# Two decoder layers on eight cores: gates in the next segment's mixing stage, norm rows written in the down projection, tiles of 384, 384 and 272, and GpSimd adding up squares

## The diff under test

- The tiles of the second segment are 384, 384 and 272 columns; the last holds 256 positions and the 16 sample tokens. The prompt segment keeps two of 512.
- The gate steps of pass n move into pass n + 1. Of the eight chunks, five stand between the first projections and the convolution, the others among the projections of the mixing stage. The last pass keeps its gates at the end (`tail_line`). The gates' norm rows go to a buffer of their own (`NP`) and are written while the next pass's first projections run.
- The next pass's norm rows (`xn`) are written in the first steps of the down projection, and its roots are taken at the end of the up projection.
- For the norm of the MLP and the next pass's norm GpSimd adds the squares of the chunks (`accumulate`); TensorE then makes a single matmul per tile (`ss`). The gates' norm and the last norm are summed as before.
- The window sums start behind the projections of their group, and the window means stand ahead of the convolution. The state products of the sample tokens (`history`) move to the up projection ahead of their pass.
- On SP's queue the mask, block and tap data come ahead of x; x for the second segment stands behind the first exchange through memory. In the first pass VectorE builds two of three convolution matrices before the first norm rows.
- GpSimd runs the whole list of steps: a weight load is issued at the step that frees its slot, in order with adds and window sums.

The core of the diff:

```diff
-    [Tile(2, 1024, 512, 0, False, 0), Tile(4, 2048, NS_TOK, 1024, True, 2), Tile(3, 1536, 512, 512, False, 1)],
+    [Tile(2, 1024, 384, 0, False, 0), Tile(3, 1408, 384, 384, False, 1), Tile(4, 1792, 272, 768, True, 2)],
...
+def mlp_line(n):
...
+            line.at(i).append(("sq", kind, n, m, t))
+            if kind == "mlp":
+                line.at(i).append(("acc", kind, n, m, t))
+                if k == 8:
+                    line.at(i + 10).append(("ss", kind, n, m, t))
+                    line.at(i + 11).append(("root", kind, n, m, t))
+            else:
+                line.at(i + 2).append(("ss", kind, n, m, t))
+                if k == 8:
+                    line.at(i + 2).append(("root", kind, n, m, t))
...
+    spread = [(c, t) for t in norm_tiles(n) for c in range(8)]
+    for k, (c, t) in enumerate(spread):
+        i = ups[len(tiles) * 7 + len(tiles) * 16 * k // len(spread)]
+        line.at(i).append(("sq", "nx", n, c, t))
+        line.at(i).append(("acc", "nx", n, c, t))
+    for t in norm_tiles(n):
+        line.at(down0 - 1 - len(tiles)).append(("ss", "nx", n, 7, t))
+    for t in norm_tiles(n):
+        line.at(down0 - 1).append(("root", "nx", n, 7, t))
+    for k, (c, t) in enumerate(spread):
+        line.at(down0 + (k // 2 if n < LAST else 3 * k)).append(("xn" if n < LAST else "fo", "nx", n, c, t))
...
+def mix_line(n, held):
...
+        front = each("u", 1) + one("win", 1) + one("past") + each("a", 0) + each("a", 1) + each("a", 2) + each("u", 0) + one("win", 0)
...
+        nple = [("nple", "", n - 1, c, t) for t in tiles_of(n - 1) for c in range(8)]
+        out = front[:1] + held + spaced(front[1:], nple, group=2) + one("wm", 1)
+        out += ple(range(0, 3)) + one("wm", 0) + ple(range(3, 5))
+    for g in range(6):
+        out += one("conv", g)
+        if g >= 2:
+            out += one("lnsum", g - 2)
...
+    out += ple([5])
+    for j in range(3):
+        out += one("nrm", j)
+    out += one("silu", 0) + each("cb", 0) + one("taps", 0) + each("cbm", 0)
+    out += one("gated", 0) + [("c", "", n, 1, tiles[0])] + one("silu", 1) + [("c", "", n, 1, t) for t in tiles[1:]] + one("gated", 1)
+    out += one("silu", 2) + ple([6])
...
+    out += each("c", 2) + [("pool", "", n, i, t) for i in range(2) for t in tiles] + ple([7])
+    out += each("cb", 2) + one("taps", 2) + each("cbm", 2)
...
+        def accumulate(kind, n, c, t):
...
+            if k == 1:
+                pool.wait_ge("sq", kind, n, self.acc_first[(kind, n, t.idx)], t.idx)
+            else:
+                pool.wait_ge("acc", kind, n, self.acc_prev[(kind, n, t.idx)], t.idx)
+            pool.wait_ge("sq", kind, n, c, t.idx)
+            out = acc if k < 7 else sq if kind == "mlp" else self.NXB[:, t.lo:t.lo + t.w]
+            nc.gpsimd.tensor_tensor(out, acc, sq, op=ALU.add).then_inc(*M.inc("acc", kind, n, c, t.idx))
...
+        for at, (what, kind, n, m, t) in enumerate(STEPS):
+            if what == "win":
+                windows(n, m)
+            elif what == "acc":
+                accumulate(kind, n, m, t)
+            for i in ready.get(at, []):
+                load(i)
```

In `sums`, for those two norms:

```diff
+                pe.wait_ge("acc", kind, n, self.acc_end[(kind, n, t.idx)], t.idx)
...
+                nc.tensor.matmul(pb[:, 0:t.w], self.ONB[:], sq, start=True, stop=True).then_inc(*M.inc("ss", kind, n, t.idx))
```

and on SP's queue:

```diff
         nc.sync.dma_start(out=self.PRM[:], in_=self.prm).then_inc(*M.dma("prm_in"))
-        load_x(SEG_TILES[0][0])
-        sp.wait_ge("x_in7", 0)
-        nc.sync.dma_start(out=self.WT, in_=self.wt[0]).then_inc(*M.dma("wt_in", 0))
-        load_x(SEG_TILES[0][1])
         nc.sync.dma_start(out=self.BKF[:], in_=self.blk).then_inc(*M.dma("blk_in"))
         nc.sync.dma_start(out=self.MSK[:], in_=self.msk).then_inc(*M.dma("blk_in"))
-        sp.wait_ge("x_in_t1")
-        for t in SEG_TILES[1]:
-            load_x(t)
...
+        nc.sync.dma_start(out=self.WT, in_=self.wt[0]).then_inc(*M.dma("wt_in", 0))
+        load_x(SEG_TILES[0][0])
+        load_x(SEG_TILES[0][1])
...
             for j in range(3):
                 shuffle(n, j)
+            if n == 0:
+                for t in SEG_TILES[1]:
+                    load_x(t)
```

More of the change, by code:

```diff
@@ L75, in pass_steps @@
         main += [("lo", m, t), ("hi", m, t)]
-    main += phase_order("ple", 8, tiles, r_head=PLE_HEAD, s_tail=2 if n == LAST else 0)
-    after = [[] for _ in main]
-    tail, last = [], []
-    def later(i, lag):
-        while lag and i < len(main):
-            i += 1
-            if i < len(main) and not main[i][2].samp:
-                lag -= 1
-        return after[i] if i < len(main) else tail
-    norm_of = {"out": ("mlp", 0, 2), "hi": ("ple", 0, 1), "ple": ("fin", 1, 2)}
-    seen = {}
@@ L90, in pass_steps @@
-    for i, (ph, m, t) in enumerate(main):
-        if ph in norm_of and (ph != "ple" or n == LAST):
-            kind, a, b = norm_of[ph]
-            seen[(kind, t.idx)] = seen.get((kind, t.idx), 0) + 1
-            done = seen[(kind, t.idx)] == 8
-            if not t.samp or done:
-                later(i, a).append(("sq", kind, m, t))
-                place = later(i, b)
-                place.append(("sum", kind, m, t))
-                if done and kind == "fin":
-                    last += [("norm", kind, m, t)] + [("fo", kind, c, t) for c in range(1 if t.samp else 8)]
-                elif done:
-                    place.append(("norm", kind, m, t))
@@ L103, in pass_steps @@
-    nx = [(c, t) for t in norm_tiles(n) for c in (range(1) if t.samp else range(8))]
-    ups = [i for i, (ph, m, t) in enumerate(main) if ph == "up" and not t.samp and m >= 8]
-    for (c, t), i in zip(nx, ups):
-        after[i].append(("sq", "nx", c, t))
-        later(i, 2).append(("sum", "nx", c, t))
-        if t.samp:
-            later(i, 2).append(("norm", "nx", c, t))
-    ends = max(i for i, s in enumerate(main) if s[0] == ("hi" if n < LAST else "up"))
-    after[ends] += [("norm", "nx", 0, t) for t in norm_tiles(n) if not t.samp]
@@ new lines, in mlp_line, with spaced @@
+    for k, (c, t) in enumerate(spread):
+        line.at(down0 + (k // 2 if n < LAST else 3 * k)).append(("xn" if n < LAST else "fo", "nx", n, c, t))
+    if PASSES[n][1] == 0:
+        for j in range(3):
+            line.at(ups[10 + 3 * j]).append(("hist", "", n + 1, j, None))
+        line.at(ups[19]).append(("hist", "", n + 1, 3, None))
+    return line
+def spaced(main, extra, every=1, start=0, group=1):
+    out, k = [], 0
+    for i, s in enumerate(main):
+        out.append(s)
+        if i >= start and (i - start) % every == 0:
+            out += extra[k:k + group]
+            k += group
+    return out + extra[k:]
@@ new lines, in tail_line @@
+def tail_line(held):
+    n, tiles = LAST, tiles_of(LAST)
+    main = [("ple", "", n, m, t) for ph, m, t in phase_order("ple", 8, tiles, r_head=4, s_tail=4)]
+    line = Line(main)
+    seen = {}
+    done = []
+    for i, (_, _, _, m, t) in enumerate(main):
+        seen[t.idx] = k = seen.get(t.idx, 0) + 1
+        line.at(i).append(("sq", "fin", n, m, t))
+        line.at(i + 1).append(("ss", "fin", n, m, t))
+        if k == 8:
+            line.at(i + 1).append(("root", "fin", n, m, t))
+            line.at(i + 2).extend([("fo", "fin", n, c, t) for c in range(8)])
+    return held + line.steps() + line.tail
@@ L142, with schedule @@
+def schedule():
+    out, held = [], []
+    for n in range(LAST + 1):
+        out += mix_line(n, held)
+        line = mlp_line(n)
+        out += line.steps()
+        held = line.tail
+    return out + tail_line(held)
+STEPS = schedule()
 MIX_ORDER = [5, 6, 7, 3, 4, 0, 1, 2]
@@ L469, in mix_rows @@
         def mix_rows(n, t):
[L470 to L493 removed]
+            pe.wait_ge("n", "nx", n - 1, 7, t.idx)
@@ L642, in gate @@
-            groups = [(("pg", n, c, t.idx), ("sg_ple", n, c, t.idx), weight("w_pg", n, c)) for c in range(PLE_HEAD)]
-            if m == 0:
-                side_by_side(groups, rows, t.w, range(4), "first")
-            elif m == 1:
-                side_by_side(groups, rows, t.w, range(4, 8), "last")
-            else:
-                for c in range(PLE_HEAD):
-                    proj(c)
-        def step(n, what, kind, m, t):
-            if what == "sum":
+                pe.wait_ge("n", "ple", n, k, t.idx)
```

962 lines of the change are left out of this document (474 added, 488 removed).

## The program it belongs to

```
n = rms_norm(h, g_mix);  z = n @ w_in                     # 1024 x 2176
a_v, a_g, u_b, c_b, c_c, c_x = split(z)                   # 384, 384, 256, 384, 384, 384
out_a = silu(layer_norm(depthwise_conv31(a_v * sigmoid(a_g)) + bias))
out_b = (means over the last 2/4/8/16 positions of u_b, minus u_b) @ pool_w * pool_scale
out_c = c_b * depthwise_conv3(c_c * c_x)
h = h + concat(out_a, out_b, out_c) @ w_out               # 1024 x 1024
h = h + square(relu(rms_norm(h, g_mlp) @ w_up)) @ w_down  # 1024 x 4096 x 1024
h = h + sigmoid(rms_norm(h, g_ple) @ w_ple_gate) * (p @ w_ple_proj)   # 1024 x 1024, 256 x 1024
```

## Where the time went without the edit

| | us |
|---|---|
| median of three runs | 1769.27 |
| fastest and slowest run | 1767.66, 1770.34 |
| profiled execution, span of the slowest core (core 6) | 1769.9 |
| spans of the eight cores | 1759.6 to 1769.9 |

### Its profile

One profiled execution on the slowest core, in us unless ns is written; L12 is line 12 of the kernel. 1 busy time (PEld: TensorE's weight loads), 2 busy tenths in 40 slices (PEclk: granted clock), 3 DMA queues, 4 the chain that ended last, 5 costly groups with the idle time before them and its releaser, 6 DMA issues.

```text
span 1769.9 us, 25520 instructions; the slowest of 8 cores (1759.6 to 1769.9 us)
## 1 busy us (share of the span) xinstructions
PE 1587.1 (90%) x9006; PEld 756.5 (43%) x9006; DVE 760.1 (43%) x1312; ACT 565.3 (32%) x1073; POOL 283.1 (16%) x473
## 2 busy tenths in 40 slices
PE   4587999998997899999699799999899789999965
PEld 1253444443463444444246344444346344444422
DVE  2545333224656237321565533321466623332256
ACT  2234553002243543200324454300324354320033
POOL 1211111111131111111014111111113111111100
PEclk9789999998998999999799999999899899999988
DMA  7925446443644354544154555544364335645432
GB/s 171 181 51 96 71 72 84 72 72 48 125 74 73 54 78 60 84 72 72 27 93 67 96 72 71 84 72 72 48 120 68 73 55 77 83 61 113 79 84 97
DMA packets 115082, 142.75 MB, mean 81 GB/s; under 512 B 52272, under 2 KB 52944, under 8 KB 114896
## 3 DMA queue, kind: packets, MB, share of 16 engines
q0 software_dynamic: 58256, 106.08, 40.9%
q1 hardware_dynamic: 56704, 35.04, 7.5%
HBM read 232.13 MB, written 16.95 MB: 141 GB/s over the span
## 4 chain that ended last, share of the span: by engine, by line
PE 77%; DVE 11%; issue 4%; DMA 3%; ACT 3%; SPq 1%; DVEq 0%; ACTq 0%
PE pb L421 39%; PE pb L622 25%; PE pb L434 7%; PE pb L461 2%; DVE N L831 2%; PE pb L504 1%; PE pb L515 1%; DMA gd<-R 1%; DVE RS L1004 1%; DMA MSK<-msk 1%; DVE R L971 1%; DVE RS L1005 1%; DVE R L928 1%; DVE H L831 1%; DMA H<-xt 1%
## 5 line engine op out<-in xcount | busy, mean ns | idle before, releaser
L421 PE MATMUL pb<-N,WS 128*128 128x512 bf16 (+1 forms) x2880 | 525.1, 334 | 17.9 <-ACT R L785 10.3
L622 PE MATMUL pb<-R,WS 128*128 128x512 bf16 (+1 forms) x2560 | 465.4, 337 | 0.0
L421 PEld LDWEIGHTS pb<-N,WS 128*128 128x128 bf16 x2880 | 238.0, 98 | 286.5 <-issue 24.9
L421 PE MATMUL pb<-R,WS 128*128 128x512 bf16 (+1 forms) x1776 | 335.8, 342 | 22.1 <-DVE R L1008 8.6
L622 PEld LDWEIGHTS pb<-R,WS 128*128 128x128 bf16 x2560 | 212.8, 97 | 241.9 <-issue 1.5
L1079 DVE TENSOR_SCALAR pb<-pb 128x512 f32<-128x512 f32 (+1 forms) x320 | 182.6, 594 | 290.5 <-PE pb L421 267.3
L702 ACT ACTIVATE SQ<-H 128x512 bf16<-128x512 f32 x224 | 138.6, 622 | 453.1 <-DVE H L1089 430.4
L785 ACT ACTIVATE R<-pb 128x512 bf16<-128x512 f32 (+1 forms) x320 | 158.6, 513 | 278.7 <-DVE pb L1079 278.7
L421 PEld LDWEIGHTS pb<-R,WS 128*128 128x128 bf16 x1776 | 149.4, 100 | 196.2 <-issue 46.9
L1088 DVE TENSOR_TENSOR pb<-pb,RS 128x512 f32<-128x512 f32 x64 | 44.8, 699 | 337.4 <-PE pb L622 337.4
L1149 POOL DMA_DIRECT2D WS<-w_up x128 | 68.0, 532 | 450.0 <-PE pb L421 398.6
(11 more groups left out here) (136 smaller groups left out, 1005.5 us busy)
## 6 DMA issues: line engine op xcount, KB each, us to landing
WS<-w_up POOLq DMA_DIRECT2D x128, 256.0 KB, 4.0
WS<-w_down POOLq DMA_DIRECT2D x128, 256.0 KB, 4.8
WS<-w_in POOLq DMA_DIRECT2D x68, 256.0 KB, 5.9
H<-xt SPq DMA_DIRECT2D x32, 256.0 KB, 7.9
WS<-w_out POOLq DMA_DIRECT2D x32, 256.0 KB, 5.2
WS<-w_pg POOLq DMA_DIRECT2D x32, 256.0 KB, 4.6
yt<-H SPq DMA_DIRECT2D x2, 2048.0 KB, 10.0
yt<-H SPq DMA_DIRECT2D x16, 256.0 KB, 3.1
```

Of the source, the lines that this page charges most:

```text
L421: ins = nc.tensor.matmul(pb[:, 0:cols], self.WS[i % NSLOT][:, k0 + k, :], rhs(k), start=(at == 0), stop=(at == len(order) - 1))
L622: ins = nc.tensor.matmul(pb[:, 0:t.w], self.WS[i % NSLOT][:, k, :], self.HID[:, kq * 8 + k, t.lo:t.lo + t.w], start=(kq == 0 and k == 0), ...
```

## A guess before measuring

The prediction took TensorE to bound the kernel, by its matmul stream and about ten waits followed by slow running. Its terms summed to -168 us from 1769.9, giving 1602 us, range 1565 to 1660.

## On the chip

New time over old: 0.9149, so faster.

The changed kernel takes 1618.6 us (median of the three runs that the comparison uses), the kernel before 1768.5; the ratio is 0.9149, 95% interval 0.9129 to 0.9169. Forecast were 1602, between 1565 and 1660.

What follows compares the result with a forecast made beforehand.

Steps and rivals of the forecast that it cites:

- Tiles: Sample passes: a block of weights costs 0.442 us in the new tile widths instead of 0.457, -24 us over two passes.
- The rival by which narrow matmuls aren't cheaper: Sample passes: a block of weights costs as much in the new widths as in the old, 1626 us; chance 0.03.
- Squares: MLP norm and next segment's norm: GpSimd adds, 20 matmuls replace 128 on TensorE, -25 us.
- waits in the output projection: Output projection, four passes: TensorE's waits for squares go with the removed sum matmuls, -10 us.
- sample up projection: Up projection of sample segments: a 272-column last tile removes losses from banks freed late, -16 us over two passes.
- GpSimd: Output projection: GpSimd's adds may lag, holding up squares and the scaled rows queued behind them, +8 us.
- Gates at three hand-overs: Down projection to next pass: the next projection follows at once, leaving 5 us of loss for the three, -49 us.
- mixing: Mixing stages, four passes: four fifths of 50 us lost stay with gates moved in, -10 us.
- a rival for it: Mixing: gates between taps and products delay banks on VectorE, three passes lose 13 us more each, 1640 us; chance 0.18.
- Start: First pass: window sums and means begin earlier, fourth block of normalisation sums ends near 89 us, -20 us.
- Last gates: Last pass's gates: three tiles end one after another, roots and rows overlap, some 6 of 22.7 us stay lost, -17 us.
- End: After the last sum: the first two tiles' outputs are scaled before the last tile is done, -5 us.

Runs made afterwards that it cites:

- the new order: Changed kernel with mixing-stage taps of channel groups two and three ahead of gate steps 6 and 7, centring ahead of the third tile's first product: 1591.6 us, 0.9018.
- the experiment on the start: Changed kernel with overlapping pieces of the exchange through memory and the second channel group's projection earlier: 1619.9 us, one run.

## Afterwards

### Why the prediction was right, and where it was wrong

*Tiles* (-24): right. The down projection of a sample segment, where nothing else changed, lost 4.1 us against 0.015 x 256 = 3.8. The rival by which narrow matmuls aren't cheaper fell. In the two other stretches of the term, the share of the tiles can't be told from the rest.

*Squares, waits in the output projection, sample up projection, GpSimd* (-25 -10 -16 +8): the stretches they lie in lost 52 where these terms and the tiles' share make 53, but not term by term. No run shows the +8 for GpSimd, and no wait in the trace is for its sums; in its place stand the waits for late products that begin the output projection (11.2 us).

*Gates at three hand-overs and mixing* (-49, -10): the stretches lost 66 for a forecast of 62. The hand-overs leave one microsecond each instead of nearly two. The mixing stage of a sample pass still lost 17 us (78.7 us up to the end of the last wait, at 511.9, with an estimated 61.5 of work by the paces above) where it lost 15 before. So the -10 were hardly there, and the step that failed in this term is that four fifths of the loss would stay with gates between taps and products. The forecast itself had named a larger loss as a sign of being wrong, and had a rival for it, whose mechanism the new order bears out: it saves 12 us in a sample pass, near the rival's price of 13, although a part of the 12 is the centring and not the gates. The rival did not decide, as a sample pass lost 2 us more than before and not 13. With the gates behind the down projection some 24 us come back at the hand-overs and 21 in the mixing stages, where the window sums lie bare, less 8 in the output and up projections; the forecast had no term for that cover.

*Start* (-20): the size was right (fourth block of normalisation sums at 88.3 us, forecast 89), and so was the chain of window sums and means, which the experiment on the start showed. The forecast had the exchange fit ahead of 80 us and missed that it ends at nearly the same time as the means, so that each hides the other. The stretch fell by 29 us and not 22; most of the rest lies between those sums and the output projection (44 us before, 36.5 now), where the mixing term has 2 or 3 for a first pass without gates.

*Last gates* (-17): this step failed. The stretch got 13 us longer, 77.2 against 64.5. The forecast counted what a late norm costs at its beginning and took the steady run of gates as bound by TensorE, as before. But the last norm is not summed as before: the change also moved its square from one step behind its gate to directly behind it, which closes a loop between ScalarE and VectorE at 2.39 us a step of 384 columns; opening it gave back 13 us.

The loop is 13 us of a miss of some 30. With it open the stretch takes 64.3 us, as long as before, so the forecast's 17 are still not there. By the paces above (estimates), the beginning did gain: some 10 us are lost there in place of 22. But in that run the last 23 us hold only 7.5 us of matmuls, where the last 28 before held 25.6. That is where roots and final rows of the first two tiles now stand among the gates, as the rows of that run show. The forecast counted what this wins at the end and put its price among the gates at nothing. That it is this price is read from the rows; the run above with one final row a step, and with two gates ahead of the third tile's norm sum, took 3 us off, which shows a part.

*End* (-5): 8.5 us instead of 18.5, so -10, as only one tile's rows are left there; this gain and the price just named are two sides of one move.

The range held because the other terms were near. That the kernel with the loop open takes 1606 where 1602 were forecast is luck in part: the last gates are still 17 us over, less 5 that the end gave beyond its term, and the start and the hand-overs gave some 10 more than theirs. The high end of the range is not the sum it names either: 1640 and half of the start's or of GpSimd's loss make 1649 or 1654, not 1660.

### What to carry to other kernels

When steps are rewritten into one list for all engines, check on each engine what stands directly behind an instruction that waits for another engine: a square ahead of the next tanh, or a gate ahead of the taps, makes a loop or a stall that no busy share shows. Work moved from the end of a run into its middle has a price there, which belongs in the sum. Work moved into a stage as cover helps only where the engine that must finish it isn't the one that the stage waits for, and where nothing of that engine's own is queued behind it. Where a wait is removed and the time stays, look for the second chain that ended within a microsecond of the first.

### What the runs showed of the hardware

Two of GpSimd's adds took 5.15 us where the ones next to them took 1.15. Both lie beside a long VectorE instruction that builds the convolution's matrices; one of them is shown. Timelines of GpSimd and VectorE in the second pass's up projection, changed kernel:

```profile
600.84 5.15 POOL L1229 TENSOR_TENSOR R<-R,SQ 128x512 f32<-128x512 f32 x1 [2.15 <-ACT SQ L751]
607.52 1.15 POOL L1229 TENSOR_TENSOR R<-R,SQ 128x512 f32<-128x512 f32 x1 [1.00 <-ACT SQ L751]
...
599.50 5.48 DVE L888 TENSOR_TENSOR DG<-MSK,PT 128x5120 bf16<-128x5120 f32 x1
```

The build ends at 604.98, and the add 1.01 us later, as if it had begun only then. The Trainium skill ("SBUF — State Buffer", SBUF: two separate sides) says that VectorE, with two inputs in SBUF, and GpSimd take one shared pair of ports for a whole instruction and the other blocks until it ends; the trace agrees with it. Nothing waited for these adds here.
